# Cross-attention of a decoder layer: another order of maximum, weighing, norm slices and output groups

### What is the reference?

```python
def cross_attention(h, m, wq, wk, wv, wo):          # h = rmsnorm(x), m = rmsnorm(mem)
    q = (h @ wq).reshape(B, S, XA_HEADS, XA_HD)     # 4 heads of 256
    k = (m @ wk).reshape(B, M, XA_HEADS, XA_HD)     # M = 256
    v = (m @ wv).reshape(B, M, XA_HEADS, XA_HD)
    s = jnp.einsum('bshd,bmhd->bhsm', q, k).astype(jnp.float32) * (XA_HD ** -0.5)
    p = jax.nn.softmax(s, axis=-1).astype(v.dtype)
    o = jnp.einsum('bhsm,bmhd->bshd', p, v).reshape(B, S, D_MODEL)
    return o @ wo
...
    x = x + cross_attention(rmsnorm(x, xa_norm[l]), rmsnorm(mem, mem_norm[l]), ...)
```

### What does the change do?

The maximum of block `i` comes ahead of the weighing of block `i - 1` on VectorE. The eight slices of chunk 1's norm are dealt out as 2, 2 and 4 behind the weighings of blocks 0, 1 and 2. Score blocks use bank pairs from a table instead of two pairs in turn. Six of the output groups of chunk 0 are put among the last scores and transposes.

```diff
+SCORE_BANKS = (0, 2, 6, 0, 2, 0, 2, 0)
...
     def sc_view(i):
-        b0 = (i % 2) * 2
+        b0 = SCORE_BANKS[i]
...
                 for hp in range(2):
-                    b = (i % 2) * 2 + hp
+                    b = SCORE_BANKS[i] + hp
                     group(("score", t, i, hp), b, ("expo", t, i, 3),
...
-            cycle = [6, 7, 0, 1, 2, 3]
-            n = [0]
-
-            def oproj(s, m):
+            def oproj(s, m, b):
                 wv = v3(weights("vos", t, m // 4), 8, 512)
-                b = cycle[n[0] % 6]
-                n[0] += 1
                 pe.wait_ge(S["pt"], at("pt", t, s * 4 + 3))
...
-            for i in range(8):
+            score(0)
+            score(1)
+            ones("xa", t, 1)
+            score(2)
+            turned(0)
+            score(3)
+            turned(1)
+            score(4)
+            turned(2)
+            score(5)
+            turned(3)
+            for i in (6, 7):
+                oproj(0, 2 * i - 12, 6)
+                oproj(0, 2 * i - 11, 7)
                 score(i)
-                if i == 1:
-                    ones("xa", t, 1)
-                if i >= 2:
-                    turned(i - 2)
+                turned(i - 2)
+            oproj(0, 4, 6)
+            oproj(0, 5, 7)
+            turned(6)
+            oproj(0, 6, 6)
+            oproj(0, 7, 7)
+            turned(7)
+            cycle = (2, 3, 0, 1, 6, 7)
             for m in range(8):
-                oproj(0, m)
-                if m == 1:
-                    turned(6)
-                if m == 3:
-                    turned(7)
-            for m in range(8):
-                oproj(1, m)
+                oproj(1, m, cycle[m % 6])
                 if m == 2:
                     ones("f2", t, 0)
...
-        def scaled(kind, t, c):
+        def scaled(kind, t, c, lo=0, hi=8):
...
-            for kc in range(8):
+            for kc in range(lo, hi):
...
                 dve.tensor_reduce(out=nm[:], in_=sc_view(i), axis=mybir.AxisListType.X, op=ALU.max, negate=True).then_inc(
                     S["nmx"], tick("nmx", t, i))
+
+            def weigh(i):
+                pm, zs = Pm[i % 3], zsm[i % 3]
                 dve.wait_ge(S["expo"], at("expo", t, i, 3))
                 dve.reciprocal(out=zs[:], in_=zs[:]).then_inc(S["zinv"], tick("zinv", t, i))
...
-            for i in range(8):
+            score(0)
+            score(1)
+            weigh(0)
+            scaled("xa", t, 1, 0, 2)
+            score(2)
+            weigh(1)
+            scaled("xa", t, 1, 2, 4)
+            score(3)
+            weigh(2)
+            scaled("xa", t, 1, 4, 8)
+            score(4)
+            weigh(3)
+            score(5)
+            weigh(4)
+            for i in (6, 7):
+                oproj(0, 2 * i - 12)
+                oproj(0, 2 * i - 11)
                 score(i)
-                if i == 1:
-                    scaled("xa", t, 1)
-            for m in range(8):
+                weigh(i - 1)
+            oproj(0, 4)
+            weigh(7)
+            for m in range(5, 8):
                 oproj(0, m)
             for m in range(8):
                 oproj(1, m)
```

More of the change, by code:

```diff
@@ L1147, in score @@
             def score(i):
-                pm, nm, zs = Pm[i % 3], nmx[i % 3], zsm[i % 3]
+                nm = nmx[i % 3]
                 dve.wait_ge(S["mm"], at("mm", "score", t, i, 1))
```

### Where does the old version spend its time?

How to read it: one execution, slowest core, us unless ns; L and a number is a source line. 1 busy time by engine, 2 the same in 40 slices (tenths; PEclk the granted TensorE clock), 3 DMA queues, 4 the chain that set the end, 5 groups by cost and what they waited for, 6 DMA issues and landing times.

```text
span 3458.1 us, 42696 instructions; the slowest of 8 cores (3444.0 to 3458.1 us)
## 1 busy us (share of the span) xinstructions
PE 3208.5 (93%) x15479; PEld 1502.3 (43%) x15784; DVE 1242.4 (36%) x1879; ACT 919.9 (27%) x1417; POOL 144.9 (4%) x278
## 2 busy tenths in 40 slices
PE   5996979999999988999999997999999999799997
PEld 2443434444444444444444444444444444344443
DVE  2121464531321254552232235463232124545312
ACT  2111442422221144151221134333122114314211
POOL 0000000000000000000000000000000000000000
PEclk9998989999999999999999999999999999899999
DMA  7459323443663522433483442334447353232443
GB/s 152 66 76 175 61 48 62 134 73 62 116 122 68 93 55 40 133 62 73 68 159 66 74 88 49 63 110 73 73 95 132 67 100 62 39 79 57 74 75 90
DMA packets 51334, 290.68 MB, mean 84 GB/s; under 512 B 5552, under 2 KB 6080, under 8 KB 26176
## 3 DMA queue, kind: packets, MB, share of 16 engines
q0 software_dynamic: 39232, 248.68, 40.3%
q1 hardware_dynamic: 11904, 39.25, 3.4%
HBM read 498.82 MB, written 20.97 MB: 150 GB/s over the span
## 4 chain that ended last, share of the span: by engine, by line
PE 86%; DVE 4%; DMA 4%; ACT 4%; issue 2%; DVEq 0%; ACTq 0%; SPq 0%; POOL 0%; POOLq 0%
PE psum_all L376 85%; DVE sb_hT L919 2%; DMA sb_slot<-w_in 1%; ACT ov_Pm L877 1%; DMA vo_s<-ov_VO 1%; DVE ov_ogT L1054 1%; DMA sb_slot<-xa_wo 1%; DMA ov_xin<-x 1%; DVE ov_nmx L1150 1%; ACT ov_osq L822 0%; ACT ov_rsn L828 0%; ACT ov_rsn L830 0%; PE psum_all L387 0%; DMA sb_slot<-xa_wv 0%; DVE ov_Pm L1156 0%
## 5 line engine op out<-in xcount | busy, mean ns | idle before, releaser
L376 PE MATMUL psum_all<-sb_hT,sb_slot 128*128 128x512 bf16 x7823 | 1759.1, 383 | 55.8 <-DMA sb_slot<-w_in 20.1
L376 PEld LDWEIGHTS psum_all<-sb_hT,sb_slot 128*128 128x128 bf16 x8000 | 786.1, 99 | 1001.3 <-issue 92.7
L376 PE MATMUL psum_all<-ov_gated,sb_slot 128*128 128x512 bf16 x2761 | 608.6, 379 | 2.9
L932 DVE TENSOR_TENSOR ov_gated<-psum_all,ov_sl 128x512 bf16<-128x512 f32 x352 | 242.2, 691 | 926.9 <-PE psum_all L376 889.8
L717 ACT ACTIVATE ov_sl<-psum_all 128x512 bf16<-128x512 f32 x352 | 209.7, 597 | 928.3 <-PE psum_all L376 913.7
L376 PEld LDWEIGHTS psum_all<-ov_gated,sb_slot 128*128 128x128 bf16 x2816 | 275.5, 98 | 332.1
L689 ACT ACTIVATE ov_sq<-sb_xT 128x2048 bf16<-128x2048 f32 x64 | 121.3, 1907 | 664.4 <-DVE sb_xT L946 381.3
L376 PE MATMUL psum_all<-sb_slot,sb_hT 128*128 128x512 bf16 x996 | 239.4, 386 | 22.8 <-ACT ov_Pm L877 12.4
L259 POOL DMA_DIRECT2D sb_slot<-ffn_w x176 | 92.9, 529 | 2006.8 <-PE psum_all L376 1988.8
L919 DVE SCALAR_TENSOR_TENSOR sb_hT<-sb_xT,sb_small,ov_rstd 128x512 bf16<-128x512 f32 x192 | 129.3, 746 | 111.6 <-ACT ov_rstd L702 111.1
L376 PEld LDWEIGHTS psum_all<-sb_slot,sb_hT 128*128 128x128 bf16 x1024 | 96.7, 99 | 133.8 <-issue 38.0
(11 more groups left out here) (124 smaller groups left out, 1914.7 us busy)
## 6 DMA issues: line engine op xcount, KB each, us to landing
sb_slot<-ffn_w POOLq DMA_DIRECT2D x88, 1024.0 KB, 9.4
sb_slot<-ffn_w POOLq DMA_DIRECT2D x88, 704.0 KB, 7.0
sb_slot<-w_in POOLq DMA_DIRECT2D x44, 1024.0 KB, 10.2
out<-sb_xT SPq DMA_DIRECT2D x16, 1024.0 KB, 11.2
ov_xin<-x SPq DMA_DIRECT2D x14, 1024.0 KB, 19.8
sb_slot<-w_up_a POOLq DMA_DIRECT2D x8, 1024.0 KB, 8.0
sb_slot<-w_mix_out POOLq DMA_DIRECT2D x8, 1024.0 KB, 10.8
sb_slot<-kq_s POOLq DMA_DIRECT2D x8, 1024.0 KB, 7.4
```

The lines of the kernel that those rows point to most:

```text
L376: ins = pe.matmul(o, a, r, start=first, stop=last)
L932: dve.tensor_tensor(out=gated[:, j, sl(s)], in0=banks[BANK.get(key, 0)], in1=sl_t[n % 2][:], op=ALU.mult).then_inc(S["gated"], tick("gated ...
```

### What were the times without the change?

| | us |
|---|---|
| time, median of 3 runs | 3505.3 |
| the three runs | 3462.47, 3505.3, 3688.02 |
| the profiled execution's own time | 3459.7 |
| its span on the slowest core (core 4) | 3458.1 |
| TensorE matmul busy | 3208.5 (93%) |
| VectorE busy | 1242.4 (36%) |
| ScalarE busy | 919.9 (27%) |
| TensorE's idle time in front of matmuls that waited for the exponentials (L877) | 12.4, 9 times |

### Faster or slower?

Change in run time: +0.87%.

| us | before | changed |
|---|---|---|
| median of 20 executions | 3466.4 | 3587.0 |
| lowest | 3458.1 | 3491.1 |
| ratio changed to before, compared executions | | 1.0087 [1.0065, 1.0109] |
| profiled execution's own time | 3459.7 | 3493.5 |
| its span on the slowest core | 3458.1 (core 4) | 3491.9 (core 1) |

The change makes the kernel slower by 0.9%, 30 us. Of the changed kernel they lie between 3491.1 and 3495.6, with a median of 3494.5; its other eleven took 3564 to 4129, and with them its median of 20 is 3587.

A forecast was written before the change was run, and what follows sets the result against it. TensorE was taken to set the time in cross-attention, at some 62.3 us a tile plus waits. Losses of 13.9 us a tile against 7 add 28 in four tiles: 3490 on 3462, 3533 on 3505; forecast 3496 us, 3472 to 3545.

The forecast's parts named there:

- the waits of the sum: Per tile of cross-attention: TensorE's predicted waits of 5.6, 4.1 and 1.1 us, summed with lower-clock losses of 1.6 and 1.5.
- block 4 waits for the norm: TensorE, done with the first four blocks at 16.5 us, waits 5.6 us for the norm's last slice at 22.0.
- lower clock behind it: TensorE's clock falls after a wait: 1.6 us behind the norm's, about 1.5 behind that for block 3's copy.
- first output group waits for the copy: ScalarE copies block 3's transposes to PT only after block 5's exponentials, leaving TensorE 4.1 us idle.
- second half waits for the last copy: The second half's first output group directly follows the last transposes and waits 1.1 us for their copy.
- the step from the sum to the time: 7 us more a tile, 28 in four, gives 3490 on 3462 and 3533 on 3505; stated as 3496 us.
- the kernel would end near 3460: If block 3's copy did not delay output groups and the clock stayed up, losses would be 7 us a tile.
- the new banks and order remove all of what tile 0 lost: In tile 0, the 3.02 us norm-sum bank wait, a slower clock and small waits would all go.

### Why the mechanism held and the predicted time did not

**The main cause.** The changed kernel is 0.9% slower (30 us) because TensorE waits twice in each of the four tiles of cross-attention, each time with matmuls at a lower clock behind the wait. The output groups moved among the last scores read the transposed probabilities of blocks 0 to 3, and block 3's copy is queued on ScalarE behind block 5's exponentials: 4.13 us idle, then 16 matmuls in 5.0 to 5.1 us instead of 3.45. Placing those groups one block later, alone, gave back 23.6 us; reordering that one copy on ScalarE, alone, 18.8. And the norm of chunk 1, dealt out among maxima and weighings, ends 21.6 us behind the first score group, so block 4 waits 5.04 to 5.33 us and runs its 16 matmuls in 5.1 to 5.4. Undoing the dealing, alone, gave back 14.0; both edits together 38.3, which ends level with the kernel before (ratio 1.0003 [0.9963, 1.0042]).

Set against the kernel before, it is the wait for block 3's copy that adds time. The norm's wait stands where the old order lost as much: in the last tile it costs 7.2 us with its slow matmuls, and before the change the wait for block 2's exponentials (4.87) and the slow matmuls behind it cost 7.0. The new banks freed block 4 from those exponentials, but dealing out the norm moved its last slice from 18.1 to 21.6 us, which took the gain back. The 7.4 us by which the last tile grew are almost all the wait for block 3's copy with its slow matmuls (5.8) and a wait of 1.37 us for the last copy.

**Right: the direction and the waits of the sum.** The prediction said 13.9 us of losses a tile against 7 before, 28 us in all, and 3490 us on a base of 3462. The four tiles grew by 8.8, 8.2, 8.8 and 7.4 us, 33.2 in all, and the compared executions take 3491 to 3496. Term by term:

| term, us a tile | predicted | measured in the last tile |
|---|---|---|
| block 4 waits for the norm | 5.6 | 5.25 |
| lower clock behind it | 1.6 | 5.38 - 3.45 = 1.9 |
| first output group waits for the copy | 4.1 | 4.13 |
| lower clock behind it | 1.5 | 5.14 - 3.45 = 1.7 |
| second half waits for the last copy | 1.1 | 1.37 |

**Wrong: the step from the sum to the time.** The prediction added its 28 us to 3462 and to 3505 (the lowest and the median of three times known before) and gave 3496 us with a range of 3472 to 3545; the median of the 20 executions is 3587, 42 us outside. The step that failed is the base and the width of the range: it put at nothing the case that more than half of the executions are long ones, though the third known time, 3688, was one. Of the changed kernel's 20 executions nine took 3491 to 3496 and eleven 3564 to 4129, so the median fell among the long ones; before the change eight of 20 were long (3587 to 3995), and the median of 3466 stayed among the others. The two waits explain the 30 us between the kernel before and these nine, and nothing of the 92.5 us from 3494.5 to 3587. Nothing here shows that the change makes long executions more frequent. That 3496 lies beside the nine short executions is partly luck: it is a blend of the sum on 3462 (3490) and on 3505 (3533), and the sum itself was 5 us short.

The prediction also said that the kernel would end near 3460, with 7 us of losses a tile, if the copy of block 3 did not hold up the output groups. With those groups one block later it took 3470.9, and the last tile lost 9.3 us (71.6 less 62.3 of work): block 4's wait and slow matmuls cost 7.2 as before, and the 1.37 us for the last copy stayed.

**Missed: a bank.** The prediction held that the new banks and order remove all of what tile 0 lost, 3.02 us for a bank among it. They do remove that wait, in tiles 0 and 2. But the new bank cycle of the second half puts its fourth output group into bank 1, and in tiles 0 and 2 the ring stands there at the norm sum issued just ahead: 0.84 us for ScalarE's logarithm, twice, where there was none before. From the timeline of tile 0 in the changed kernel:

```profile
704.92 8.79 PE L379 MATMUL psum_all<-ov_PT,sb_slot 128*128 128x512 bf16 x40 [0.84 <-ACT ov_lnv L706]
```

**Mis-sized: the clock and the last wait.** Both clock terms were 0.2 to 0.3 us short in the last tile, and so was the wait for the last copy, while the wait for the norm was 0.35 too long: a weighing was put at 1.15 us, and in the busy stretch the next instruction follows its start by 1.07 (3175.31 to 3176.38), and a maximum by 1.13 instead of 1.22.

**The queue and the clock.** In the changed kernel block 3's transposes ended at 3192.8 us, and ScalarE then stood idle for 1.05 us with their copy queued behind block 5's exponentials, until the maximum that these wanted came. The Trainium skill, "PSUM — Partial Sum Buffer", section "Engine vs sequencer instructions", says that the queues of ScalarE and VectorE are strict FIFO (first in, first out); the trace agrees, by that 1.05 us. Behind gaps of 5.25 and 4.13 us the 16 matmuls have a mean granted clock of 0.65 and 0.68, near 0.50 (1.2 GHz) at first and 1.00 (2.4 GHz) at their end; behind 1.37 and 0.23 us it is 1.00 throughout. The Trainium skill, "TensorE: Matmul & The Clock Gate", Part 1, says that a gate passes half or all of TensorE's clock by how busy the engine has lately been; these rows agree.

**Open.** Whether the new order can beat the old one was not settled: with both parts mended the interval of the ratio spans 1, though four of five executions lie under all of the kernel before, and no run took out the waits of 1.37 and 0.84 us.

### What carries over to other kernels?

Before putting independent work into a gap, ask when its last input is written, and by which engine, and list what that engine has queued ahead of it: a copy of 1 us behind four exponentials that wait for a maximum costs 4 us, and reordering that one queue gives most of it back. Dealing a long operation out among short ones helps only if nobody waits for its last piece; here the last slice ended 21.6 us behind the first scores, and 17.2 in one piece. A gap is worth more than its length where the matmuls behind it run at half clock: here three gaps of 0.8 us in place of one of 5.25 saved about 4 us a tile. And where the known times of one kernel differ by more than the effect of a change (3462, 3505 and 3688 us here, against 30), a range for the median has to hold the long ones too.

### What did the runs show of the hardware?

Three waits of 0.8 us with matmuls between them, and a single wait of 1.37, left the granted clock at 1.00, while the stretches behind waits of 4.13 and 5.25 us had 0.68 and 0.65 as a mean, 1.7 and 1.9 us lost in 16 matmuls of 512 columns. Behind the 3.02 us gap of the kernel before, which followed a norm sum of 8 matmuls, the clock was 0.50 too, for the first 2.4 us (four matmuls in 1.87 us; the group of 16 took 4.9 where it takes 3.45 at the full clock). The size of the loss behind the same 4.13 us gap varied: 16 matmuls took 5.0 us in tile 0 of the changed kernel and 5.9 us in tile 0 of the kernel with the norm in one piece.
